# Attention bias stored 128 times in DRAM and read with a skewed pitch, and weight halves rounded behind the norm

**Profiler page.** The page is one execution under the profiler, slowest core; times in us unless marked ns, Lnnn a source line. Parts: engine busy times, 40 slices in busy tenths (PEclk is TensorE's granted clock), DMA queues, the critical chain, the costliest instruction groups (busy, mean ns, idle before and its releaser), DMA issues.

```text
span 3061.3 us, 43186 instructions
## 1 busy us (share of the span) xinstructions
PE 2958.5 (97%) x17348; PEld 2627.3 (86%) x17348; DVE 1926.9 (63%) x1970; ACT 1536.3 (50%) x1851; POOL 556.0 (18%) x276
## 2 busy tenths in 40 slices
PE   7999999999999998999999999999979999999998
PEld 7888898999888897878787787877869989788898
DVE  5524345554544256989999898999955544642454
ACT  4234314434334323877777777777844353552343
POOL 2000100000100100444454444444410000000000
PEclk9999999999999998999999999999989999999999
DMA  6334344555334343889898898988955534123452
GB/s 240 137 119 150 138 142 169 185 180 176 140 124 150 121 156 144 341 321 361 328 351 336 322 365 320 356 333 325 365 202 182 190 124 166 69 83 124 165 187 90
DMA packets 92534, 648.77 MB, mean 212 GB/s; under 512 B 10147, under 2 KB 13475, under 8 KB 14304
## 3 DMA queue, kind: packets, MB, share of 16 engines
q1 hardware_dynamic: 87984, 639.21, 56.6%
q10 hardware_dynamic: 4400, 7.44, 0.7%
HBM read 645.52 MB, written 1.10 MB: 211 GB/s over the span
## 4 chain that ended last, share of the span: by engine, by line
PE 89%; DVE 4%; ACT 3%; issue 2%; POOL 1%; DMA 0%; ACTq 0%; DVEq 0%; SPq 0%
PE O L760 15%; PE O L806 9%; PE O L808 8%; PE O L807 8%; PE O L1196 6%; PE O L1197 6%; PE O L1198 6%; PE S L1220 3%; PE S L1217 3%; PE S L1223 3%; PE O L787 3%; PE S L807 2%; PE S L808 2%; PE S L806 2%; PE O L968 2%
## 5 line engine op out<-in xcount | busy, mean ns | idle before, releaser
L2221 DVE TENSOR_TENSOR parts<-ring,parts 128x1024 fp32r<-128x1024 f32 x504 | 875.0, 1793 | 61.7 <-ACT parts L1607 61.7
L1607 ACT ACTIVATE parts<-ring 128x1024 fp32r<-128x1024 f32 x672 | 708.1, 1060 | 238.4 <-PE O L1198 169.9
L1832 DVE TENSOR_TENSOR parts<-ring,parts 128x1024 fp32r<-128x1024 f32 x348 | 428.7, 1237 | 492.3 <-ACT parts L1375 492.1
L806 PE MATMUL O<-parts,parts 128*128 128x256 f32 x2208 | 634.9, 288 | 34.7 <-POOL parts L1749 30.7
L1375 ACT ACTIVATE parts<-ring 128x1024 fp32r<-128x1024 f32 x348 | 366.9, 1059 | 554.0 <-PE O L808 434.9
L808 PE MATMUL O<-parts,parts 128*128 128x256 f32 x2208 | 628.7, 285 | 0.0
L807 PE MATMUL O<-parts,parts 128*128 128x256 f32 x2208 | 628.6, 285 | 0.0
L1756 POOL TENSOR_TENSOR parts<-ring,parts 128x1024 fp32r<-128x1024 f32 x168 | 469.1, 2792 | 692.4 <-ACT parts L1607 692.4
L760 PE MATMUL O<-arena,ring 128*128 128x256 f32 x2304 | 503.2, 379 | 0.0
L760 PEld LDWEIGHTS O<-arena,ring 128*128 128x128 f32 x2304 | 436.2, 190 | 62.4 <-issue 3.9
L806 PEld LDWEIGHTS O<-parts,parts 128*128 128x128 f32 x2208 | 425.2, 193 | 43.8 <-issue 23.9
(11 more groups left out here) (278 smaller groups left out, 3302.3 us busy)
## 6 DMA issues: line engine op xcount, KB each, us to landing
ring<-in_moe_w SPq DMA_DIRECT2D x336, 1024.0 KB, 5.2
ring<-in_ffn_w SPq DMA_DIRECT2D x108, 1024.0 KB, 4.8
ring<-in_w_in SPq DMA_DIRECT2D x96, 1024.0 KB, 4.8
ring<-in_w_kv SPq DMA_DIRECT2D x16, 1024.0 KB, 4.9
ring<-in_w_out SPq DMA_DIRECT2D x12, 1024.0 KB, 4.8
ring<-in_w_br_rg SPq DMA_DIRECT2D x8, 1024.0 KB, 4.8
ring<-in_w_br_xa SPq DMA_DIRECT2D x8, 1024.0 KB, 4.8
ring<-in_w_br_ml SPq DMA_DIRECT2D x8, 1024.0 KB, 4.8
```

Source lines behind the costliest of these rows:

```text
L806: pe.matmul(out, hi, x_hi, start=start, stop=False, skip_group_check=True)
L1607: act.activation(moe_w["w_hi"][h % NWE], ring[:, u % NS, (h % 2) * 1024:(h % 2 + 1) * 1024], ACT.Copy)\
L1832: dve.tensor_tensor(part(h, "w_lo"), half_of_unit(h), part(h, "w_hi"), ALU.subtract).then_inc(w_lo, 1)
L2221: dve.tensor_tensor(moe_w["w_lo"][h % NWE], ring[:, u % NS, (h % 2) * 1024:(h % 2 + 1) * 1024], moe_w["w_hi"][h % NWE], ALU.subtract).then ...
```

**Timings so far.**

- time, median of 3: 3064.63 us
- profiled execution: 3063.03 us, span 3061.3 us, mean granted clock 0.982
- PE busy: 2958.5 us (97%)
- DVE busy: 1926.9 us (63%)
- ACT busy: 1536.3 us (50%)
- POOL busy: 556.0 us (18%)
- chain that ended last: PE 89%, DVE 4%, ACT 3%, issue 2%, POOL 1%
- DMA: 648.77 MB, mean 212 GB/s
- q10 (the queue of ACT): 4400 packets, 7.44 MB

**Computes.**

```python
for l in range(DEPTH_2):
    x = x + 0.5 * swiglu_2(rmsnorm(x, ffn1_norm[l]), ffn1_w1[l], ffn1_w3[l], ffn1_w2[l])
    h = rmsnorm(x, mix_norm[l])
    x = x + hybrid_mixer(h, w_in[l], b_gate[l], ...)      # projection pa = columns of h @ w_in
...
# dilated_group_attention, for each group
rel_steps = ki[None, :] - qi[:, None]
bias = bias_tab[t5_bucket(rel_steps * dilation)].transpose(2, 0, 1)
scores = scores + bias.astype(jnp.float32)
scores = jnp.where(valid[None, None, :, None], scores, NEG_INF)
```

**Change tried.** The rows are stored 128 times, once per partition of the later load (three stores of 8x128x512, straight after the rows are made, without a wait). After the FFN's last product, three loads of 128x8x384 with a pitch of one copy less one element bring the bias into its place, in the right order; the flip products and the copies from their banks are gone. ACT now rounds one weight half between the issues and the root of the norm and two behind the root, and DVE forms one low part before the norm and two after it. The norm's sum follows the FFN directly.

```diff
--- before.py
+++ after.py
@@ -135,7 +135,6 @@
 
 
 
-BIAS_NORM = 10
 KV_NORM = 6
 ML_FIRST = 3
 MEM_SLOTS = [("o", j) for j in range(4)] + [("ay", j) for j in range(4)]
@@ -243,10 +242,7 @@
         p.ffn(f, {w: f"ffn{f}_{w}_2" for w in ("w1", "w3", "w2")}, FF2)
 
     ffn_b(1)
-    for h in range(GROUPS * HA):
-        if h == BIAS_NORM:
-            p.out("nsum", N_MIXB)
-        p.out("bias", h)
+    p.out("nsum", N_MIXB)
     for kind, n, at in (("qd", 6, 0), ("kd", 6, 6), ("vd", 6, 12)):
         for j in range(n):
             p.unit("w_in_2", at + j, kind, j)
@@ -443,9 +439,6 @@
 
         onehot = vd.rearrange("p m c -> p (m c)")[0:33, 0:GROUPS * 512].rearrange("p (g m) -> p g m", g=GROUPS)
         brow = scr[0:HA, 0:GROUPS * 512].rearrange("p (g m) -> p g m", g=GROUPS)
-        brevs = [v.rearrange("p (h m) -> p h m", h=HA)
-                 for v in (kd.rearrange("p k t -> p (k t)"), vd.rearrange("p m c -> p (m c)"),
-                           arena[:, b_qk:b_qk + HA * 384])]
         sq_b = qd[:, 0:KD, :]
         assert b0 <= 18 * 2048 + 48, b0
 
@@ -517,7 +510,7 @@
         O = [ctx.enter_context(nc.psum_tensor(f"O{n}", [P, 512], F32)) for n in range(NB)]
         S = ctx.enter_context(nc.psum_tensor("S", [P, 4, 512], F32))
         S2 = S[:, :, :].rearrange("p b c -> p (b c)")
-        brow_dram = nc.dram_tensor("bias_rows", [GROUPS * HA, 512], F32, kind="Internal").ap()
+        brow_dram = nc.dram_tensor("bias_rows", [P, GROUPS * HA, 512], F32, kind="Internal").ap()
 
 
         loaded = [sem(f"slot{n}_loaded") for n in range(NS)]
@@ -1296,13 +1289,7 @@
             hidden(1)
             second(1)
 
-            for h in range(GROUPS * HA):
-                if h == BIAS_NORM:
-                    norm_sum(N_MIXB)
-                b = bank("bias", h)
-                if h % HA == 0:
-                    pe.wait_ge(rows_loaded[h // HA], 16)
-                pe.matmul(b[:, 0:384], flip, brevs[h // HA][:, h % HA, :], start=True, stop=True).then_inc(bank_full, 1)
+            norm_sum(N_MIXB)
             for kind in ("qd", "kd", "vd"):
                 for j in range(6):
                     from_parts((kind, j), dil, X_DIL if (kind, j) == ("qd", 0) else None)
@@ -1676,18 +1663,23 @@
                 copy(brow[:, g, :], lambda b: b[0:HA, :], "brow", g)
             for g in range(GROUPS):
                 evacuated(act, "brow", g)
-            act.dma_start(brow_dram.rearrange("(g h) m -> h g m", g=GROUPS), brow).then_inc(rows_stored, 16)
-            act.wait_ge(rows_stored, 16)
             for g in range(GROUPS):
-                shifted = bass.AP(tensor=brow_dram.tensor, offset=g * HA * 512, ap=[[1, P], [512, HA], [1, 384]])
-                act.dma_start(brevs[g], shifted).then_inc(rows_loaded[g], 16)
+                copies = bass.AP(tensor=brow_dram.tensor, offset=g * HA * 512,
+                                 ap=[[512, HA], [GROUPS * HA * 512, P], [1, 512]])
+                act.dma_start(copies, brow[:, g, :].unsqueeze(1).broadcast_to((HA, P, 512))).then_inc(rows_stored, 16)
             hidden(1, N_FFN1B)
             square(N_MIXB)
-            split_ahead(plan.half_of["qd", 0])
-            for h in range(GROUPS * HA):
-                if h == BIAS_NORM:
-                    root_mean(N_MIXB)
-                copy(bias[:, h, :], lambda b: b[:, 0:384], "bias", h)
+            act.wait_ge(acc_units, FF1 + EXPERTS * FF1 + FF2)
+            act.wait_ge(rows_stored, 16 * GROUPS)
+            for g in range(GROUPS):
+                skewed = bass.AP(tensor=brow_dram.tensor, offset=g * HA * 512 + P - 1,
+                                 ap=[[GROUPS * HA * 512 - 1, P], [512, HA], [1, 384]])
+                act.dma_start(bias[:, g * HA:(g + 1) * HA, :], skewed).then_inc(rows_loaded[g], 16)
+            first = plan.half_of["qd", 0]
+            split_high(first)
+            root_mean(N_MIXB)
+            split_high(first + 1)
+            split_high(first + 2)
             high_parts(h_ready, 8 * N_MIXB, hT, dil)
             for i, (kind, j) in enumerate(DIL_UNITS):
                 for h in (plan.half_of[kind, j] + NW, plan.half_of[kind, j] + NW + 1):
@@ -2323,8 +2315,11 @@
             acc = FF1 + EXPERTS * FF1 + FF2
             second(1, acc, 0.5, N_MIXB)
             dve.wait_ge(x_added, 8)
-            split_ahead(plan.half_of["qd", 0])
+            first = plan.half_of["qd", 0]
+            split_low(first)
             norm(N_MIXB, hT)
+            split_low(first + 1)
+            split_low(first + 2)
             for i, (kind, j) in enumerate(DIL_UNITS):
                 for h in (plan.half_of[kind, j] + NW, plan.half_of[kind, j] + NW + 1):
                     if h < plan.half_of[DIL_UNITS[-1]] + 2:
@@ -2333,8 +2328,8 @@
                     b = filled(dve, "vd", j)
                     dve.tensor_copy(vd[:, :, j * 256:(j + 1) * 256], b[:, :].rearrange("p (m c) -> p m c", m=TT))\
                        .then_inc(freed("vd", j), 1)
-            for h in range(4):
-                evacuated(dve, "bias", GROUPS * HA - 1 - h)
+            for g in range(GROUPS):
+                dve.wait_ge(rows_loaded[g], 16)
             for _halves, summed, turned, s, t, v in slots_b():
                 if turned is not None:
```

**Forecast.** The prediction took PE, busy 97% of the span, as the bound, with the change acting in two gaps between its large stages: 11.8 - 1.5 + 2.1 = 12.4 us less, 3052.2 us, range 3047.5 to 3059.5 us.

**After the run.** Run time went up by 1.4%.

The kernel after the change takes 3108.14 us against 3065.11 us, a ratio of 1.0143 (95% interval 1.0126 to 1.0161): 43.0 us slower. The profiled execution has a span of 3104.8 us (3061.3 us before) and a mean granted clock of 0.973 (0.982). PE is busy 12.6 us less (2945.9 us), as the flip products are gone; yet PE idles 43.5 + 12.6 = 56 us more.

A forecast was written before the change was run, and what follows sets the result against it.

The forecast's parts named there:

- The sign: Whole kernel: the change was to make it faster, by 12.4 us, with a chance of 0.89.
- 2.1 us gained at the start of the FFN: Start of the FFN: ACT's 2.1 us wait before three issues goes, if the stores' issues cost ACT what the loads' did.
- Six ring slots should cover it: Stores of 6.3 MB beside the weights: 17 us at 370 GB/s, twice that on half the engines, covered by six slots.
- other side: Stores drain slowly, holding ACT at the third issue or the weights behind them some 25 us: about 3077 us; slower 0.08.
- The second term: End of the FFN: projection starts 11.8 us earlier without flip products, less 1.5 us for slower POOL and lower clock.
- the sum: Gap at the FFN's end from 2468.7: issues 2.9, rounding, root, reciprocal, tile, parts, hand-overs 0.3, giving 2476.8, 11.8 us earlier.
- The range: Whole kernel's time: 3047.5 to 3059.5 us around 3052.2 us.

**Why the prediction was wrong.**

**The sign: issuing a store was priced like issuing a load.** The prediction put the three stores at the 2.9 us of ACT that three loads of the same number of packets took, and so saw 2.1 us gained at the start of the FFN. They held ACT for 55.4 us (0.31, 13.57 and 41.46 us with short gaps), and PE stood 49.8 us longer there. This is the main cause of the 43.0 us: with the same copies stored in 24 pieces of 256 KB along the FFN, at 0.27 us an issue, the kernel took 3054.72 us instead of 3108.14 us (3066.08 us for the kernel before, beside it).

**Why ACT was held.** In these runs an issue ended only when enough of the earlier packets had left. In the change about 330 packets had left at the end of the second issue and 1362 at the end of the third, so 2048 - 330 = 1718 and 3072 - 1362 = 1710 were waiting. With the same stores read from eight partitions that lie apart, 318 and 1325 had left, and 1730 and 1747 were waiting. Half of the engines served these stores, so the queue took about 215 packets per engine. It counts packets and not bytes: a single store of the same 6.3 MB in 1024 larger packets was taken in 0.31 us, where 1710 packets of 2 KB are 3.5 MB. When all engines served the stores, 620 had left at the end of the issues and some 2450 were waiting. So the room is not one fixed total, but 153 per engine is not 215 either; how it is counted stays open.

**Why they drained at 51 GB/s.** The prediction took 370 GB/s, or half if eight source partitions used half of the engines, 17 to 34 us for 6.3 MB. Half of the engines is right (DMA share 0.46). But with eight neighbouring partitions read over and over each packet of 2 KB took 0.295 us; from eight partitions that lie apart it took 0.084 us, with 205 GB/s on the same number of engines, and from 128 partitions 0.093 us, with 380 GB/s on all of them. In those two kernels the three issues took 14.6 us and 4.5 us, and the kernels 3066.10 us (no difference from before, ratio 1.0007) and 3058.49 us (ratio 0.9973). They also lay the copies differently in DRAM (16 KB apart with the eight spread partitions, 48 KB in the change), which was not tested alone; the change's own loads read the 48 KB layout at some 380 GB/s, and runs of 6 KB in it were written hardly faster per byte than runs of 2 KB.

The rule behind the half is in the Trainium skill, page "DMA: Bandwidth & Descriptors", section "Why a DMA increments its semaphore by 16 and not by 1": a DMA of ACT or SP runs on the largest number of engines up to 16 that divides the slowest dimension of both sides, here 8. The traces agree (shares 0.46 and 0.53 for eight partitions, near 1 for 128). The rule behind the rest is in the Trainium skill, page "SBUF — State Buffer", section "Door 1: The DMA port swizzle (why `[64,N]` ≈ `[32,N]`)": bandwidth goes by how many of 16 ports the partitions reach, four neighbours share one, each gives 27.2 GB/s. By it, an estimate, partitions 0 to 7 reach two ports (54 GB/s; measured 51) and 0, 9, ... 63 reach eight (218 GB/s; measured 205). That the ports are the cause is this agreement; the runs by themselves show that the rate goes with the choice of partitions.

**"Six ring slots should cover it" held only by the size of the packets.** The prediction expected the ring of six weight slots to cover the stores' traffic, and named late weights as part of its other side. With packets of 2 KB beside the FFN's weights, both in the change after the hold and with the stores issued in 24 small pieces, ACT never waited for a weight. With the same bytes in one store of 6 KB packets, a packet took 0.79 us, a weight unit landed after 38.7 us instead of 4.8 us, ACT waited 63.0 us for weights, and the kernel took 3085.49 us though no issue held ACT.

**The second term had the right mechanism and was too large: 10.3 us predicted, 6.9 us measured.** The prediction expected the projection to start earlier once the 24 flip products were gone, by 11.8 us less 1.5 us for a slower POOL and a lower clock. PE's second rounding in the projection (the second weight half that ACT rounds once PE has freed its place) came 6.9 us earlier after the end of the FFN. What was missing of 3.4 us: the first low part on POOL started 8.2 us after the end of ACT's square and not 7.4, as DVE's first low weight half (1.23 us), which the sum left out, stood in front of the reciprocal, which started 0.9 us after the root had ended (2525.35 against 2524.47). The three issues took 3.55 us and not 2.9, but began before the square had ended, so they cost only 0.2 us, and the hand-overs took almost none of the 0.3 us in the sum. POOL's eight low parts took 8.54 us instead of 5.56 in the kernel before, 3.0 us. And from their end to that second rounding it was 5.1 us instead of 4.0, with a granted clock of 0.50 in 2538 to 2540 us, where it was 1.00 before in 2495 to 2497.5 us. The last two make 4.0 us where 1.5 had been put down for both. The slower low parts come from DVE: with the low parts moved behind the norm, seven took 0.73 us, but the first started 2.8 us later, and the time was the same (ratios 0.9967 and 0.9964). The Trainium skill says on the page "SBUF — State Buffer", section "SBUF: two separate sides", that DVE, with two inputs in SBUF, and GpSimd, where it reads SBUF, exclude each other for a whole instruction; the trace agrees, as the one low part that started beside two weight halves of DVE took 2.33 us and ended 0.6 us after them.

**The range.** The other side was named, a hold at the third issue, with 3077 us and a chance of 0.08. The hold began at the second issue and was twice as long as the 25 us allowed for. The profile before had shown the third load's issue at 1.85 us after 0.42 and 0.60 us, which may already be a queue that fills at 370 GB/s.

**What to carry to other kernels.**

Price a DMA's issue by the room of its queue: some 150 to 215 packets per engine were waiting here when an issue was held, and what goes beyond held the issuing engine at the rate of the drain, with all its later work. Judge that rate by the SBUF side too: a repeated store from eight neighbouring partitions ran at 51 GB/s where the same bytes ran at 205 GB/s from eight spread partitions and at 380 GB/s from 128. If such a store must be, issue it in small pieces through a long stage that leaves the queue idle, and keep its packets small beside a stream of weights.

**What the runs showed that was not expected.**

- Eight neighbouring partitions went with a factor 4 against eight that lie apart (0.295 and 0.084 us for a packet of 2 KB), on the same number of engines; of what the stores do, only the spacing of the copies in DRAM differed as well.
- Larger packets moved the loss instead of ending it: stored in runs of 6 KB instead of 2 KB, the bytes went no faster (0.787 us a packet) and the issue no longer held ACT, but the weights landed after 38.7 us instead of 4.8 us, and the kernel was still 19 us slower than before.
- While PE formed no products, held up by ACT, the granted clock was 0.57 in 2272 to 2285 us and 0.50 in 2285 to 2327 us; it was back at 1.00 in 2335 to 2350 us, where PE was busy throughout. In the gap at the FFN's end it was 0.50 in 2525 to 2535 us; before, with flip products running up to 2487 us, it was 1.00 in 2487 to 2490 us and 0.66 in 2490 to 2495 us. A granted clock of 0.50 is the level of 1.2 GHz, 1.00 that of 2.4 GHz.
